# Which expert granules are loaded during the routing, in both mixture-of-experts layers

## What was changed

During the routing SP issues granule 3 and granule 4 (both of the group known ahead). After `order_ok` it issues granules 0 and 1 only. Granule 0 moves to slot 2 (`slot_of`); granule 4 lies in slot 0, where granule 0 was. Granule 2 also belongs to slot 2, behind granule 0: SP waits for `gd` of group 0, reads the four expert numbers again, and issues it, ahead of granule 5. From granule 5 on every slot and every wait is as it was. The count that TensorE waits for comes from `landed`. The branch for overflowing experts, which is not taken here, reloads granules 0, 1 and 4.

```diff
+def slot_of(n):
+    return 2 if n == 0 else n % RING
+
+def landed(n):
+    return 64 * sum(1 for m in range(n + 1) if slot_of(m) == slot_of(n))
+
 def load_granule(sp, K, A, layer, n, experts_of):
...
-        sp.dma_start(K.ring[n % RING][:, j, :], src).then_inc(K.g_in[n % RING], 16)
+        sp.dma_start(K.ring[slot_of(n)][:, j, :], src).then_inc(K.g_in[slot_of(n)], 16)
...
             def _(sp):
-                load_granule(sp, K, A, layer, GRANULES, range(GROUPS))
+                for n in (GRANULES, GRANULES + 1):
+                    load_granule(sp, K, A, layer, n, range(GROUPS))
                 sp.wait_ge(order_ok, 1)
                 first = ranked(sp, K, TURNS[0])
-                for n in range(GRANULES):
+                for n in range(GRANULES - 1):
                     load_granule(sp, K, A, layer, n, first)
...
     def sync(sp):
+        sp.wait_ge(gd, 1)
+        load_granule(sp, K, A, layer, GRANULES - 1, ranked(sp, K, TURNS[0]))
         for x in range(1, NW):
...
-                if n < RING:
+                if n <= RING:
                     continue
...
-                pe.wait_ge(K.g_in[n % RING], 64 * (n // RING + 1))
+                pe.wait_ge(K.g_in[slot_of(n)], landed(n))
```

More of the change, by code:

```diff
@@ L3025, in first_product @@
                             r = slice(32 * j, 32 * j + 32)
-                            last = pe.matmul(ps[i][r, :], xT[i][:, k, r], ring[n % RING][:, j, kk * 512:(kk + 1) * 512],
+                            last = pe.matmul(ps[i][r, :], xT[i][:, k, r], ring[slot_of(n)][:, j, kk * 512:(kk + 1) * 512],
                                              start=k == 0, stop=k == KD - 1)
@@ L3059, in second_product @@
                             r = slice(32 * j, 32 * j + 32)
-                            last = pe.matmul(ps[bank_pair(q)[h]][r, :], hT[i][:, kk, r], ring[n % RING][:, j, kk * D + h * 512:kk * D + (h + 1) * 512],
+                            last = pe.matmul(ps[bank_pair(q)[h]][r, :], hT[i][:, kk, r], ring[slot_of(n)][:, j, kk * D + h * 512:kk * D + (h + 1) * 512],
                                              start=kk == 0, stop=kk == 1)
@@ L3190, in load @@
                     expert_weights(sp, K, A, layer, e, s, w_in[s])
-                for g in range(GRANULES):
-                    sp.wait_ge(K.g_in[g], 64)
+                for n in (0, 1, GRANULES, GRANULES + 1):
+                    sp.wait_ge(K.g_in[slot_of(n)], 64)
                 for b in range(4):
@@ L3200, in _ @@
                 sp.wait_ge(ym, count)
[L3201 to L3205, removed]
+                first = ranked(sp, K, TURNS[0])
+                for n in (0, 1, GRANULES + 1):
+                    for j, e in enumerate(first if n < GRANULES else range(GROUPS)):
+                        piece = A["moe_w"][layer][ds(e, 1)][:, n % GRANULES].rearrange("e p n -> p (e n)")
+                        sp.dma_start(K.ring[slot_of(n)][:, j, :], piece).then_inc(anew, 16)
+                sp.wait_ge(anew, 16 * 3 * GROUPS)
             @block.gpsimd
```

## What the kernel has to compute

```python
def expert_block(args):
    xb, e = args
    hb = jax.nn.silu(xb @ w1[e]) * (xb @ w3[e])
    return hb @ w2[e]
```

## Baseline

| | us |
|---|---|
| median of 3 runs | 3341.21 (3339.03 to 3343.17) |
| the profiled execution | 3333.22, its span 3331.2 |
| TensorE busy in the span | 2808.5 (84%) |
| VectorE, ScalarE, GpSimd busy | 1572.0, 922.5, 329.4 |

### One profiled run, no edit

How to read it: one execution, slowest core, us unless ns; L and a number is a source line. 1 busy time by engine, 2 the same in 40 slices (tenths; PEclk the granted TensorE clock), 3 DMA queues, 4 the chain that set the end, 5 groups by cost and what they waited for, 6 DMA issues and landing times. The chain is left out here.

```text
span 3331.2 us, 42951 instructions
## 1 busy us (share of the span) xinstructions
PE 2808.5 (84%) x16699; PEld 1819.9 (55%) x16699; DVE 1572.0 (47%) x2525; ACT 922.5 (28%) x1516; POOL 329.4 (10%) x395
## 2 busy tenths in 40 slices
PE   5999789797999999999999895987778758877781
PEld 3678678575888878865555584332222553322220
DVE  3148778458777756734555556111111671111115
ACT  6112322244322325434433331100000531101013
POOL 0000045200000000111111001111110001101000
PEclk8999899898999999999999996999989979989996
DMA  7511200222323347630000125999999549999995
GB/s 292 198 51 38 76 1 1 114 74 66 108 97 116 108 138 252 194 116 10 7 7 4 52 98 206 378 419 420 419 418 398 226 172 367 419 420 419 418 416 237
DMA packets 195546, 663.60 MB, mean 199 GB/s; under 512 B 41911, under 2 KB 82942, under 8 KB 140558
## 3 DMA queue, kind: packets, MB, share of 16 engines
q1 hardware_dynamic: 176910, 627.26, 48.5%
q0 software_dynamic: 18432, 33.60, 2.7%
HBM read 614.36 MB, written 79.95 MB: 208 GB/s over the span
## 5 line engine op out<-in xcount | busy, mean ns | idle before, releaser
L3026 PE MATMUL psum<-moe_ring,hreg 128*32 128x512 f32 x3008 | 356.5, 630 | 77.6 <-DMA moe_ring<-in_moe_w 76.0
L3112 DVE TENSOR_TENSOR ex_hb<-ex_sil,psum 128x256 f32<-128x256 f32 x64 | 27.0, 421 | 602.4 <-ACT ex_sil L3085 602.4
L3026 PEld LDWEIGHTS psum<-moe_ring,hreg 128*32 128x32 f32 x3008 | 112.4, 115 | 316.4 <-issue 259.6
L1348 PE MATMUL psum<-gu_hi,x1r 128*128 128x512 f32 x712 | 230.6, 400 | 9.2 <-DVE x1r L1475 5.0
L1701 PE MATMUL psum<-dn_op 128*128 128x512 f32 x924 | 212.8, 393 | 4.3 <-DVE dn_op L1796 4.3
L1701 PEld LDWEIGHTS psum<-dn_op 128*128 128x128 f32 x924 | 175.3, 190 | 41.8 <-DVE dn_op L1796 5.1
L3085 ACT ACTIVATE ex_sil<-psum 128x256 f32<-128x256 f32 x64 | 24.5, 384 | 591.6 <-PE psum L3026 591.6
L3026 PE MATMUL psum<-x,hreg 128*32 128x512 f32 x1088 | 134.5, 651 | 52.9 <-DMA x<-in_moe_w 52.8
L3060 PE MATMUL psum<-moe_ring,hreg 128*32 128x512 f32 x1408 | 159.4, 604 | 17.7 <-issue 11.7
L1348 PEld LDWEIGHTS psum<-gu_hi,x1r 128*128 128x128 f32 x712 | 135.9, 191 | 42.7 <-DVE gu_lo L1471 7.8
L1348 PE MATMUL psum<-gu_hi,gu_er 128*128 128x512 f32 x504 | 158.8, 390 | 0.0
(11 more groups left out here) (626 smaller groups left out, 5687.5 us busy)
## 6 DMA issues: line engine op xcount, KB each, us to landing
moe_ring<-in_moe_w SPq DMA_DIRECT2D x288, 1024.0 KB
x<-in_moe_w SPq DMA_DIRECT2D x96, 1024.0 KB
x<-in_w_down SPq DMA_DIRECT2D x77, 256.0 KB, 3.0
x<-midrow SPq DMA_DIRECT2D x77, 256.0 KB, 3.3
XF<-in_w_ada SPq DMA_DIRECT2D x16, 1024.0 KB, 6.0
moe_ring<-yrow SPq DMA_DIRECT2D x16, 1024.0 KB, 18.6
xrow<-x SPq DMA_DIRECT2D x24, 512.0 KB, 2.6
x<-xrow SPq DMA_DIRECT2D x24, 512.0 KB, 11.0
```

Of the source, the lines that this page charges most:

```text
L1348: last = pe.matmul(ps[4 * (u % 2) + BANK[i]][:, :], weight(u, i, w)[:, k, :], x[i][:, k, :], start=k == 0 and n == 0, stop=k == 3 and n == 2)
L3026: last = pe.matmul(ps[i][r, :], xT[i][:, k, r], ring[n % RING][:, j, kk * 512:(kk + 1) * 512], start=k == 0, stop=k == KD - 1)
L3112: dve.tensor_tensor(hb[i][:, :], sil[q % 2][:, :], ps[i][:, DE:2 * DE], ALU.mult).then_inc(hbd, 1)
```

## A guess before measuring

TensorE up to granule 9's release, then the unbroken stream of loads, was taken as the bound. A 6.1 us wait plus 1.9 us slower block, 8.0 a layer, 16.0 in both, took 3341.21 to 3357.2 us; range 3349 to 3366.

## Measured

The kernel needs nearly the same time, 0.41% more.

The changed kernel takes 3351.55 us (median of 6 runs, 3350.98 to 3356.02) against 3338.88 us of the kernel before in the same runs (3335.39 to 3343.17): a ratio of 1.0041, with an interval of 1.0028 to 1.0054, so 9 to 18 us more. It was forecast at 3357.2 us, 16.0 more, and slower.

What follows compares the result with a forecast made beforehand.

Steps and rivals of the forecast that it cites:

- What bounds the layer: In each expert loop, TensorE runs without a break until it releases granule 9; from there an unbroken stream of loads.
- Four granules for four: Four granules load before gd and 44 remain behind it, before and after, so no transfer leaves the bound stretch.
- the rival that wanted it faster: Loads bound the layer from gd on, and 4.19 MB leave that stretch: 10.0 us twice, 3321 us; chance 0.04.
- the early load of granule 4: In the routing, its transfer fills 1.1 us of DMA time; worth nothing, since the engines stand still afterwards until gd.
- The reads: SP's four register reads between gd and granule 2's first DMA: 2.7 us, bounds 2.4 and 3.0.
- The load of granule 2: From its issue behind gd to landing: 14.0 us, including one gather, bounds 12.7 and 17.7.
- The Trainium skill's price: Another estimate for granule 2's load: 2.0 us plus the bytes at 436 GB/s, 11.6 us for 4.19 MB.
- TensorE's wait: At group 0's second product, TensorE waits for granule 2: 6.1 us a layer, bounds 4.5 and 10.1.
- The slow block: The matmul block behind TensorE's idle wait for granule 2 takes 1.9 us longer, out of 1.5 to 2.9.
- The limit of "about 4 us": A TensorE wait of over about 4 us costs 1.5 to 2.9 us more in the block behind it.
- The sum: Wait plus slower block: 8.0 us a layer, bounds 6.0 and 13.0; 16.0 us in both layers.
- The signs named: In the changed profile: a wait of about 6 us on moe_ring, a longer block, a wider hole around granule 9.

Runs made afterwards that it cites:

- busy_x0: Kernel before with 8 more keep_busy matmuls ahead of the second product of group 0, in both layers, no load moved: ratio 1.0036 to the kernel before.
- busy_x9: Kernel before with 8 more keep_busy matmuls ahead of the second product of group 9, where TensorE waits for loads: ratio 0.9996 to the kernel before.
- third_late: Changed kernel without granule 4 loaded in the routing; it follows granule 2 after gd instead: ratio 1.0067 to the kernel before.
- known_third: Kernel before with the group known ahead worked on third instead of second, and the slots dealt anew: ratio 0.9982 to the kernel before, median 3330.80 us.
- reads_first: Changed kernel with the four register reads put ahead of the wait for gd: ratio 1.0027 to the kernel before.
- warm_wait: Changed kernel with 6 keep_busy matmuls ahead of TensorE's wait for granule 2: ratio 1.0039 to the kernel before.
- known_third_short: known_third with six instead of eight pairs of keep_busy matmuls ahead of the first transposes: ratio 0.9988 to the kernel before.

## Review

### Why the prediction was right, point by point

**What bounds the layer.** TensorE up to granule 9's release, the stream of loads from there on: this held in the kernel before and in the changed one. busy_x0 and busy_x9 show it with one and the same delay at two places. Two experiments leave this state and mark its limits: in third_late the loads queue at granule 9, and its issue alone no longer sets the layer's end; in known_third the hole is gone and TensorE's new waits do not count.

**Four granules for four.** That no transfer leaves the bound stretch was right as a count, and the rival that wanted it faster did not come true. What the text did not price is what the early load of granule 4 is worth by itself; it called it nothing. third_late gives it 6.7 us in both layers: without it the hole closes and the later loads queue. That term was swallowed in the sum, since both halves of the exchange were taken together.

**The reads.** 2.4 us in both layers, the lower of the two bounds, where 2.7 was taken.

**The load of granule 2.** 14.0 was taken, 14.9 and 14.7 us came (from issue to use: 2112.20 - 2097.31 and 2797.29 - 2782.62), within the bounds of 12.7 and 17.7. The gathers' share was sized too small: one gather was taken, 1.25 us, and 0.93 and 0.87 MB of them moved in the load's time, 2.2 and 2.1 us at 418 GB/s. With the issue 2.24 us earlier it was 0.37 MB, and the same load took 13.35. So the reads cost twice, once on SP and once by pushing the load into the gathers. The Trainium skill's price (page DMA: Bandwidth & Descriptors, Anatomy of one DMA), 11.6 us as an estimate in the prediction, is for the path through GpSimd; for these loads through SP the trace has 13.26 us at the least (reads_first, second layer, gathers of 0.35 MB beside it), so it does not agree here.

**TensorE's wait.** 6.1 us forecast; 20.99 - 14.31 = 6.7 and 20.76 - 14.31 = 6.5 measured. The reads were sized 0.3 too long and the load 0.7 to 0.9 too short.

**The slow block.** 1.9 us forecast; 1.4 and 1.9 measured (5.08 and 5.57 less 3.64). That it is the clock, warm_wait showed. The limit of "about 4 us" of idle time was wrong, and rows 13 already spoke against it with 6.50 us behind 3.74: reads_first has a slow block behind 3.50 us, while a wait of 3.64 had none.

**The sum.** 8.0 us a layer forecast, 7.6 and 8.4 measured, 16.0 in both, as forecast. The terms and the path were right; that the sum agrees to 0.1 us is luck. The load's shortfall is partly made up by the reads and, in the first layer, by the slow block, and a layer's time scatters by about 1 us. The median of the runs moved by 12.7; the interval of the ratio holds 16.0. Whether the rest is scatter of the runs or something in the unprofiled ones can't be said from these numbers.

**The signs named.** The new wait on `moe_ring` in place of VectorE, no other new wait up to granule 9, the deeper hole, an unchanged stretch behind it: all there. The first DMA of granule 2 is 6.10 - 3.69 = 2.4 us later than granule 4's was, at the edge of the 2.4 to 3.0 given.

### What to carry to other kernels

A load that is moved ahead gains only what the resource that ends last gets from it: in a ring with a fixed number of slots, one granule early is another one late, and what counts is which of the two the bound engine is waiting for. Before such an exchange, look for the last place where the transfers stand still and ask who releases them there; here that was TensorE, and putting light groups ahead of the heavy one, so that the ring stands less full, made the kernel 3 to 9 us faster, where the early load made it slower. Reads of registers between a wait and the DMA that it guards are paid in full, and are better put ahead of the wait.

### What the runs showed of the hardware

Two waits of nearly the same length left TensorE at different clocks: 32 matmuls took 5.16 us behind 3.50 us of idle time (reads_first, granted clock 0.50 for the first 3.0 us) and 3.64 behind 3.64 (1.00). In the second layer, behind the same wait, they took 5.34 us behind 2.63 us of idle time in known_third (the clock is 0.73 over the first 2.6 us and 0.63 over the rest) and 3.64 behind 2.64 in known_third_short (1.00). So the length of the wait alone does not tell. What decides it was not tried.

The same 4 MB of weights took 13.35 us from issue to use with 0.37 MB of gathers moved beside it, and 14.89 with 0.93 MB, when it was issued 2.24 us later; in the second layer 13.26 us with 0.35 MB and 14.67 with 0.87.
